# Seven raw and four split weight buffers instead of five and five, with a new order of steps

## The edit

RAW goes from 5 to 7 and RING from 5 to 4, so WIDE_RING goes from 10 to 9. A raw slot takes 4 KB of each partition and a split slot 8 KB, so the room in all stays the same. STEPS is put in another order, with other "ahead" entries: at most 4 until `values` 4, where up to 6 and then 8 stood before. The blocks, their products and the bytes loaded are the same.

```diff
 UNIT = 1024
-RAW = 5
-RING = 5
+RAW = 7
+RING = 4
 WIDE_RING = RING + 5
...
 STEPS = [
...
-    ("rope", 3, 1), block("r_gate", 0), ("ahead", 6), ("split_s", 0), ("scores", 6), ("take", 6), ("scores", 7),
-    ("take", 7), ("late", 0), ("split_s", 1), ("split_s", 2), ("split_s", 3), ("late", 1), block("r_gate", 1),
-    block("sum_x", 0), block("sum_x", 1), block("values", 0), block("values", 1), block("sum_x", 2),
-    block("r_gate", 2), block("r_gate", 3), block("sum_x", 3), block("values", 2),
-    block("sum_x", 4), ("ahead", 4), ("ahead", 2), ("ahead", 8), block("values", 3), block("sum_x", 5),
-    block("values", 4), block("sum_x", 6), block("values", 5), block("sum_x", 7), block("values", 6),
-    block("values", 7), ("o_norm", 0), block("g_b", 0), ("yb_turn", 0), ("yb_turn", 1), block("g_b", 1),
-    ("yb_turn", 2), ("yb_turn", 3), ("ahead", 5), block("w_b", 0), ("ahead", 3), block("w_b", 1, 0, 6), ("m_turn", 0), block("w_b", 1, 6, 8), block("w_o", 0, 0, 2), ("m_turn", 1), block("w_o", 0, 2, 8),
+    ("scores", 4), ("rope", 3, 0), ("scores", 5), block("w_a", 0), ("ahead", 4), ("take", 4), ("take", 5),
+    block("w_a", 1), ("keys", 3, 1, 1), ("rope", 3, 1), block("r_gate", 0), ("split_s", 0), ("scores", 6),
+    ("take", 6), ("scores", 7), ("take", 7), ("split_s", 1), ("late", 0), ("split_s", 2), ("split_s", 3),
+    block("r_gate", 1), ("late", 1), block("sum_x", 0), block("sum_x", 1), block("values", 0), block("values", 1),
+    block("r_gate", 2), block("r_gate", 3), block("sum_x", 2), block("sum_x", 3), block("values", 2),
+    block("sum_x", 4), block("values", 3), block("values", 4), ("ahead", 7), block("sum_x", 5), block("sum_x", 6),
+    block("values", 5), block("sum_x", 7), block("values", 6), block("values", 7), ("ahead", 6), ("o_norm", 0),
+    block("g_b", 0), ("yb_turn", 0), ("yb_turn", 1), block("g_b", 1), ("yb_turn", 2), ("yb_turn", 3),
+    block("w_b", 0), ("ahead", 4), ("ahead", 3), block("w_b", 1, 0, 6), ("m_turn", 0), block("w_b", 1, 6, 8),
+    block("w_o", 0, 0, 2), ("m_turn", 1), block("w_o", 0, 2, 8),
 ]
```

More of the change, by code:

```diff
@@ L117 @@
 STEPS = [
[L118 to L127, removed]
@@ L128 @@
-    ("keys", 3, 1, 0), block("mix", 1), block("g_a", 1), ("ya_turn", 0), ("keys", 3, 0, 1), ("scores", 4),
-    ("rope", 3, 0), block("w_a", 0), block("w_a", 1), ("scores", 5), ("take", 4), ("take", 5), ("keys", 3, 1, 1),
-    ("rope", 3, 1), block("r_gate", 0), ("ahead", 6), ("split_s", 0), ("scores", 6), ("take", 6), ("scores", 7),
-    ("take", 7), ("late", 0), ("split_s", 1), ("split_s", 2), ("split_s", 3), ("late", 1), block("r_gate", 1),
-    block("sum_x", 0), block("sum_x", 1), block("values", 0), block("values", 1), block("sum_x", 2),
@@ L133 @@
-    block("r_gate", 2), block("r_gate", 3), block("sum_x", 3), block("values", 2),
-    block("sum_x", 4), ("ahead", 4), ("ahead", 2), ("ahead", 8), block("values", 3), block("sum_x", 5),
-    block("values", 4), block("sum_x", 6), block("values", 5), block("sum_x", 7), block("values", 6),
-    block("values", 7), ("o_norm", 0), block("g_b", 0), ("yb_turn", 0), ("yb_turn", 1), block("g_b", 1),
-    ("yb_turn", 2), ("yb_turn", 3), ("ahead", 5), block("w_b", 0), ("ahead", 3), block("w_b", 1, 0, 6), ("m_turn", 0), block("w_b", 1, 6, 8), block("w_o", 0, 0, 2), ("m_turn", 1), block("w_o", 0, 2, 8),
+    ("wk", 1, 0), ("rope", 0, 0), ("own", 0), ("trig", 0), ("trig", 1), ("wk", 1, 1), ("keys", 1, 0, 0), ("own", 1),
@@ new lines @@
+    ("stat", 8), ("stat", 9), ("rope", 0, 1), ("keys", 1, 1, 0), block("q", 0), ("q_rope", 0), ("keys", 1, 0, 1),
+    ("ahead", 3), ("trig", 2), ("spread", 0), ("q_turn", 0), block("q", 1), ("q_rope", 1), ("scores", 0),
+    ("rope", 1, 0), ("stat", 3), ("ahead", 4), block("a_in", 0), ("keys", 1, 1, 1), ("ahead", 1), ("stat", 0),
+    ("pool_rows", 0), ("stat", 4), ("stat", 1), ("scores", 1), block("a_in", 1), ("pool", 0), ("pool_rows", 1),
+    ("wk", 2, 0), ("wk", 2, 1), block("a_in", 2), ("pool", 1), ("pool_rows", 2), ("keys", 2, 0, 0), ("stat", 5),
@@ new lines @@
+    ("keys", 2, 1, 0), block("a_in", 3), ("stat", 2), ("stat", 6), ("pool", 2), ("rope", 1, 1), ("pool_rows", 3),
+    ("stat", 7), ("take", 0), ("take", 1), ("keys", 2, 0, 1), ("ahead", 4), block("a_gate", 0), ("scores", 2),
+    ("rope", 2, 0), ("take", 2), ("q_turn", 1), ("wk", 3, 0), ("wk", 3, 1), ("keys", 2, 1, 1), block("a_gate", 1),
+    block("mix", 0), ("keys", 3, 0, 0), ("pool", 3), block("g_a", 0), block("mix", 1), ("scores", 3),
+    ("rope", 2, 1), ("keys", 3, 1, 0), ("take", 3), block("g_a", 1), ("ya_turn", 0), ("keys", 3, 0, 1),
```

## The computation

```python
h = rms_norm(x, norm_in)
a_in, a_gate, q, k, v, r_gate, g_a, g_b = split(h @ w_in)   # v, r_gate: 2048 columns, others 1024
ya = (pool_mixer(a_in, w_pool, pool_scale) * silu(a_gate)) @ w_a
yb = (retention(rotary(q), rotary(k), v) * silu(r_gate)) @ w_b   # w_b: 2048 x 1024
y = sigmoid(g_a) * ya + sigmoid(g_b) * yb
out = rms_norm(x + y @ w_o, norm_out)
```

## Baseline

| | us |
|---|---|
| median of 3 runs (range) | 316.99 (315.42 to 318.29) |
| the profiled execution, its own time | 316.65 |
| its span on the slowest core | 314.0 |
| spans of the eight cores | 308.9 to 314.0 |
| TensorE matmul busy | 298.7 (95%) |
| VectorE busy | 242.1 (77%) |
| ScalarE busy | 185.8 (59%) |

### One profiled run, no edit

One profiled execution on the slowest core, in us unless ns is written; L12 is line 12 of the kernel. 1 busy time (PEld: TensorE's weight loads), 2 busy tenths in 40 slices (PEclk: granted clock), 3 DMA queues, 4 the chain that ended last, 5 costly groups with the idle time before them and its releaser, 6 DMA issues.

```text
span 314.0 us, 4946 instructions; the slowest of 8 cores (308.9 to 314.0 us)
## 1 busy us (share of the span) xinstructions
PE 298.7 (95%) x1504; PEld 252.5 (80%) x1504; DVE 242.1 (77%) x299; ACT 185.8 (59%) x255; POOL 10.7 (3%) x29
## 2 busy tenths in 40 slices
PE   6899999999999999999999998999999999989972
PEld 6786788799989898888888887888888878868761
DVE  0768877688888667989877899867686888797873
ACT  3664656744543767374554688666665687676562
POOL 0000010000002000000000000000000003000001
PEclk9799999999999999999999999999999999999997
DMA  5999899796969698779827998998999997999921
GB/s 141 276 330 305 242 280 294 259 263 172 273 198 270 199 254 286 185 217 273 246 94 232 290 285 279 283 314 258 307 253 310 292 273 241 266 308 296 267 114 67
DMA packets 23288, 78.45 MB, mean 250 GB/s; under 512 B 2720, under 2 KB 3616, under 8 KB 23264
## 3 DMA queue, kind: packets, MB, share of 16 engines
q1 hardware_dynamic: 22656, 76.61, 82.4%
q0 software_dynamic: 320, 1.31, 1.3%
q10 hardware_dynamic: 288, 0.24, 0.2%
HBM read 77.62 MB, written 0.52 MB: 249 GB/s over the span
## 4 chain that ended last, share of the span: by engine, by line
PE 64%; DMA 16%; DVE 8%; ACT 4%; issue 4%; SPq 3%; POOL 0%; POOLq 0%; DVEq 0%; ACTq 0%
PE pair L476 9%; DMA w_raw<-in_wstream 9%; PE pair L478 9%; PE pair L477 9%; PE proj L476 6%; PE proj L477 6%; PE proj L478 6%; DMA x_raw<-in_x_turned 4%; PE proj L557 4%; PE turn L653 3%; PE turn L478 3%; PE turn L477 3%; PE turn L476 3%; DMA trig_q<-in_trig_q 2%; DVE ring_lo L964 2%
## 5 line engine op out<-in xcount | busy, mean ns | idle before, releaser
L739 ACT ACTIVATE ring_hi<-w_raw 128x1024 fp32r<-128x1024 f32 x81 | 85.3, 1061 | 64.6 <-DMA w_raw<-in_wstream 40.3
L964 DVE TENSOR_TENSOR ring_lo<-w_raw,ring_hi 128x1024 fp32r<-128x1024 f32 x81 | 96.8, 1222 | 27.9 <-ACT ring_hi L739 26.4
L476 PE MATMUL pair<-x_hl,wk_hi 128*128 128x512 f32 x128 | 51.3, 401 | 2.6 <-DVE x_hl L967 2.6
L478 PE MATMUL pair<-x_hl,wk_lo 128*128 128x512 f32 x128 | 50.6, 395 | 0.0
L477 PE MATMUL pair<-x_hl,wk_hi 128*128 128x512 f32 x128 | 50.4, 394 | 0.0
L476 PE MATMUL proj<-ring_hi,own_hl 128*128 128x512 f32 x80 | 31.9, 398 | 0.0
L476 PEld LDWEIGHTS pair<-x_hl,wk_hi 128*128 128x128 f32 x128 | 24.4, 191 | 9.0 <-issue 4.2
L477 PE MATMUL proj<-ring_lo,own_hl 128*128 128x512 f32 x80 | 31.6, 395 | 0.0
L478 PE MATMUL proj<-ring_hi,own_hl 128*128 128x512 f32 x80 | 31.4, 393 | 0.0
L478 PEld LDWEIGHTS pair<-x_hl,wk_lo 128*128 128x128 f32 x128 | 24.4, 190 | 5.3
L477 PEld LDWEIGHTS pair<-x_hl,wk_hi 128*128 128x128 f32 x128 | 24.5, 191 | 4.9
(11 more groups left out here) (197 smaller groups left out, 565.1 us busy)
## 6 DMA issues: line engine op xcount, KB each, us to landing
w_raw<-in_wstream SPq DMA_DIRECT2D x113, 512.0 KB, 6.7
w_raw<-in_x_rows SPq DMA_DIRECT2D x9, 512.0 KB, 7.1
w_raw<-in_x_cols SPq DMA_DIRECT2D x8, 512.0 KB, 6.0
x_raw<-in_x_turned SPq DMA_DIRECT2D x8, 256.0 KB, 6.9
x_raw<-in_x_turned SPq DMA_DIRECT2D x4, 512.0 KB, 12.0
decay<-in_decays POOLq DMA_DIRECT2D x4, 320.0 KB, 8.0
trig_k<-in_trig_k SPq DMA_DIRECT2D x2, 512.0 KB, 17.4
w_raw<-in_own_turned SPq DMA_DIRECT2D x2, 376.0 KB, 16.6
```

Of the source, the lines that this page charges most:

```text
L476: nc.tensor.matmul(dst, a_hi, b_hi, start=first, stop=False)
L478: return nc.tensor.matmul(dst, a_lo, b_hi, start=False, stop=last)
L739: return nc.scalar.activation(dst, src, ACT.Copy, scale=scale)
L964: return nc.vector.tensor_tensor(dst, src, hi.bitcast(F32), ALU.subtract)
```

## Forecast, written ahead of the run

The prediction took TensorE to set the time almost everywhere, busy for 298.7 of 314.0 us. From 317.0 us it took off 1.5 (1.2 for m_lo, 0.3 for smaller waits), giving 315.5 us, range 312.8 to 318.6.

## Measured

Faster: a run takes 1.2% less time than it did.

| | before | after |
|---|---|---|
| median, us | 316.46 (315.42 to 318.29, 4 runs) | 313.12 (4 runs; three of them 312.71 to 313.23) |
| the profiled execution, its own time | 316.65 | 313.00 |
| span of its slowest core | 314.0 | 310.0 |
| spans of the eight cores | 308.9 to 314.0 | 307.8 to 310.0 |

The ratio is 0.988 with a 95% interval of 0.9834 to 0.9926: 1.2% faster. The fastest core gained about 1 us and the slowest 4 us; the cores now end almost together.

A forecast was written before the change was run, and what follows sets the result against it.

The forecast's parts named there:

- the gain comes from the weight supply: Across the kernel: the change touches only the weight supply, and can only win back TensorE idle time, about 15 us.
- How the buffers help: From 160 to 180 us, DMA at 0.66: seven raw buffers use the slack, holding 16 units for 15, about 1.8 us earlier.
- The sum: Whole kernel: minus 1.2 us late and minus 0.3 us for smaller waits, so 317.0 - 1.5 = 315.5 us.
- term for the small waits: Around 190 and 260 us: smaller TensorE waits shrink, counted as minus 0.3 us.
- the wait for m_lo: Near 301 us TensorE stands 1.7 us for a remainder; transfers 1.8 us earlier remove most, counted as minus 1.2 us.
- a gain of over 1%: Whole kernel faster by over 1%: chance 0.20, against 0.67 for within 1% and 0.13 for slower by over 1%.
- The narrower ring: ScalarE's splits, four buffers: 18 waits for TensorE, 18.9 us, each start a unit later, 1.4 us, or 25 us in all.
- its feared cost: In r_gate, projections without keys beside them: if a fifth of ScalarE's 25 us reaches TensorE, the kernel takes about 322 us.

## Review

### Why the prediction was half right

The main cause of the measured outcome is that seven raw buffers instead of five let more weight transfers be under way late in the kernel. From 200 to 290 us the eight cores moved 286 GB/s in the mean before and 298 after, and the waits of TensorE for late weights are gone. With five raw buffers in the kernel after, and nothing else changed, the ratio to the kernel before went from 0.988 to 1.029. The new order with the old buffers, five raw and five split, took 322.2 to 327.0 us (1.023). The new buffers in the old order, with "ahead" entries cut to fit them, gave 0.994 (0.9907 to 0.9968), about half of the gain of 1.2%. The other half is less well explained: a part of it is a wait of 0.4 to 1.8 us on every core, which the traces put down to the order of VectorE's work, and in whose place 0.3 us are left.

**That the gain comes from the weight supply was right, for about half of it.** TensorE is busy for 95% of the span before; of its 15.3 us of idle time on the slowest core 4.7 fall before 180 us and 7.9 after 300 us. When the late transfers of the kernel before were halved, its waits for late weights after 260 us (yb_lo, the low part for the w_b products, 1.3 us, and m_lo, that for the w_o products, 1.7 us on its slowest core) vanished, and it took 314.5 us instead of 316.4 (0.9946).

**How the buffers help was wrong.** The prediction had the queue use the idle DMA time from 160 to 180 us and gain one unit of lead. The share of that window fell instead on each of the eight cores, from 0.63 to 0.79 before to 0.51 to 0.66 after (core 5: 0.66 and 0.65). It fell to 0.42 to 0.65 with the new buffers in the old order too. The queue still waited there for VectorE to free a buffer, for 17.0 of the 20 us on core 5, after 19.7 before. Up to 180 us the cores moved 244 GB/s in the mean in both kernels. What rose was the rate afterwards: over 200 to 290 us each core had 281 to 289 GB/s before and 297 to 300 after. In all the runs with whole transfers each core had 293 to 301 where seven loads could be under way late, and 268 to 291 where only five could.

An estimate from the rows shows what five buffers can pass. A raw buffer is taken for the transfer (median 6.5 us from 200 to 290 us on core 5), for ScalarE's copy (1.06) and VectorE's remainder (1.22), with some 0.3 us between them, so 9.1 us in all. Five buffers of 0.524 MB then pass 5 x 0.524 / 9.1 = 288 GB/s, which is what core 5 measured from 200 to 260 us. For some 2.6 of those 9.1 us the buffer holds data that have landed and are being split. With seven buffers the transfers take 8.2 us: 7 x 0.524 / 10.8 = 340 GB/s. Core 5 measured less, 296 from 200 to 260 us and 329 from 280 to 290, so by then something other than the count of buffers held the rate; buffers that wait for a split slot may be a part of it, which was not tried. The sum is bookkeeping, as the transfer time itself grows with the number under way: it explains the 288, and does not forecast the rate with seven. The Trainium skill, "DMA: Bandwidth & Descriptors", section "Specifications", puts the limit of memory bandwidth for a core at about 358 GB/s. The traces agree: from 280 to 290 us the cores after had 325 to 336, and the highest such window was 362, on one core with seven loads under way late and five early.

**The sum was too small, and its term for the small waits was the one mis-sized most.** The prediction took 1.5 us: 1.2 for the wait for m_lo, and 0.3 for the smaller waits near 190 and 260 us. On the slowest core before, m_lo gave back 1.7. The smaller waits gave back 2.0 instead of 0.3: 0.7 for s_lo near 192 us and 1.3 for yb_lo near 276. A wait of 0.7 for q_n near 56 us, which the sum did not have, went too, and the whole came to 4.4 us. Two causes are behind these. m_lo and yb_lo waited for late weights. s_lo (the low part of the scores) stood behind the low part of a unit that was split ahead of its use; this wait is gone in every kernel whose "ahead" entry at that place is at most 4, also with five raw buffers. What made q_n wait was not traced. The median fell by 3.3 us, since the slowest core sets it and other cores, at 311.7 to 313.9 us before, had lost as much in other places. The cores that had lost little, 308.9 to 309.1 us before, ended at 307.8 to 310.0 after. The change takes the spread away more than it makes a core faster. The measured 313.1 us was inside the range, but a gain of over 1% had been given a chance of only 0.20.

**The narrower ring did what was forecast on ScalarE, and its feared cost did not come.** Its waits for TensorE to release a slot rose from 18.9 to 39.7 us on core 5, by 20.8; the forecast was 25 us more, with the fear that a fifth of it would reach TensorE. TensorE shows 0.3 us of waiting for ring_lo. ScalarE is busy for only 59% of the span, and its waits for the transfers shrank from 40.3 to 10.7 us. The same waiting, moved to a place where the data have already landed, cost nothing here.

**What stays open.** The prediction had nothing on the order of the steps by itself. That order costs time without the buffers, at 1.023, where its slowest core lost 4.8 us at one wait for g_lo, the low part of the weighted sums ahead of the values. That it splits fewer units ahead, and so leans on raw ones, is a reading of the code and was not tried by itself. It also reorders steps from the start of the kernel on, which the diff leaves out. Whether it adds to the buffers is not settled: buffers alone 0.994, both 0.988, with intervals that overlap, though all eight runs of the first (313.7 to 316.5 us) were longer than the three of the second (312.7 to 313.2). How much of either ratio comes from the "ahead" entries was not separated. Nor were seven raw buffers tried in the old order without the smaller ring.

### What to carry to other kernels

Count how long a load buffer is taken, from the start of its transfer until the engine that reads it lets go. If buffers x size / that time is about the rate that the trace shows (here 288 GB/s by both), the number of buffers may be the limit though the DMA engines look busy. Another landing buffer may then be worth more than another buffer for split data; here two of 4 KB for each partition replaced one of 8 KB. With five raw buffers the fifth split slot made little difference (1.023 with it, 1.029 without, intervals that overlap).

Before pricing such a change, list the small waits of every core and find out what each waits for. Those that share a source go together, and the slowest core, not the typical one, sets the time. A wait that stays when the transfers are halved is not one for late data, and may only be a matter of order.

### What the runs showed of the hardware

The share of time for which the DMA engines are busy hides the depth of the queue: on core 5 it was 0.96 from 200 to 260 us at 288 GB/s with five buffers, and 0.96 at 296 with seven; from 280 to 290 us it was 0.97 at 284 and 0.99 at 329. A share near one is no sign that the rate is at its limit.

Single transfers of 512 KB late in the kernel vary: the median was 6.5 us, up to 7.8 us on the chain of the kernel before, and one took 10.85 us on the chain of the kernel with five raw and four split buffers. This suggests that spare buffers have to cover the long ones, not the median; it was not tried by itself.

A long stop of TensorE was followed by a slow stretch. With five raw and four split buffers the slowest core stood for 2.85 us before 254.9 us; its granted clock was 0.97 from 251 to 255 us, 0.50 from 255 to 258, and 0.98 from 258 to 262. With the new order and five of each, the slowest core stood for 4.8 us and then had 0.51 from 255 to 260 us. In the kernel before no core had less than 1.00 in any stretch of 5 us between 180 and 200 or 260 and 300 us, with waits there of up to 2.0 us.
